# Another order of ScalarE's steps in an RWKV-7 decoder trunk

## The edit

ScalarE's order string is another, with one step more in BACK; the final state's copy (SOP) becomes a step of its own behind the output copy (R). DENSE takes pieces 7 and 8 together in phase 5, piece 9 in phase 7 and piece 10 in phase 9. The square root of the group norm moves behind one more yield in FRONT. VectorE takes piece 8 in phase 6 in place of 7. No instruction is added or left out.

```diff
--- before.py
+++ after.py
@@ -389,15 +389,15 @@
 
 
         ORDER = {"pe": "FDBDFBFDBFBDFFBDFBDFBDFBDFBDFBDBBDBD", "dve": "FBFDFDBDBDFBFFFBDFBDFBDFBDDFBDFBBBDBD",
-                 "act": "FBDFBDFDBFBDDFFBFBFDBFBDDFBDFBDBBBDD"}
+                 "act": "DFBDFBDFDBFBDFFBDDFBFBDFBFBDDFBBBBDDB"}
         TAIL = {"pe": ("UFUBBUUFUBFUUFBUBFUBUUFUUFBUFUBUBUUFUBUUBUUBUFBUFU",
                        "BNUNBBBNBBNBBUNBUBUBBB",
                        "UNUUUUNUUNNN"),
                 "dve": ("UUFBUUUBFUBUFUUBFFBFUFUBUUFUBFUBUUUUFBBUUBUUBFUUUFB",
                         "NBBBBUNUBNBNBBNBBBBBU",
                         "UUUUUNUUNNNUUUUUUN"),
-                "act": ("UUFUUBUBFUUFUUBBBUBFUFUBUUBUBFUUFUFUUBUBUUFUUFUFBBUUU",
-                        "NBUBBNBBBNBNBBBNBUBB",
+                "act": ("UUFUUBUBFUUFUUBBBUBFUFUBUUBUBFUUFUFUUBUBUUFUUFUFBBBUUU",
+                        "NBUBBNBBBNBNBBBNBUBBB",
                         "NUUUUUUUNUUUUNUNN")}
 
         def weave(order, program, *parts, units=None):
@@ -1358,7 +1358,7 @@
                         z.nact.done(act.activation(z.YT, z.YT, ACT.Sqrt), "sd")
 
                 if part == DENSE:
-                    slots = {0: 2, 1: 3, 2: 4, 3: 5, 4: 6, 5: 7, 7: 8, 9: 9, 11: 10}
+                    slots = {0: [2], 1: [3], 2: [4], 3: [5], 4: [6], 5: [7, 8], 7: [9], 9: [10]}
                     for ph in range(PHASES[DENSE]):
                         if ph == 4:
                             act.wait_ge(pc_used, p * PIECES + 7)
@@ -1380,8 +1380,8 @@
                             act.wait_ge(pc_used, p * PIECES + 12)
                             await_step(z.dve, "bonv", -1)
                             z.dact.done(act.activation(z.V, D1[:, 0:T], ACT.Copy), "v")
-                        if ph in slots:
-                            piece_hi(p, slots[ph])
+                        for j in slots.get(ph, []):
+                            piece_hi(p, j)
                         yield
                     return
 
@@ -1413,8 +1413,8 @@
                         act.activation(flat(z.TOK[:, t, :, :]), (PA, PB)[t][:, :], ACT.Copy)
                     act.activation(flat(z.TS[:, 0:2, :]), PC[:, T:T + 2 * HN], ACT.Copy)
                     z.act.done(act.activation(z.TS[:, 2, :], PC[:, T + 2 * HN:T + 3 * HN], ACT.Copy, scale=HIGH), "tok")
+                    yield
                     norm("sd")
-                    yield
                     yield
                     yield
                 for lv in LEVELS[part]:
@@ -1812,7 +1813,7 @@
                                                              op1=ALU.add), "done")
 
                 if part == DENSE:
-                    slots = {0: 2, 1: 3, 2: 4, 3: 5, 4: 6, 5: 7, 7: 8, 10: 9, 11: 10}
+                    slots = {0: 2, 1: 3, 2: 4, 3: 5, 4: 6, 5: 7, 6: 8, 10: 9, 11: 10}
                     for ph in range(PHASES[DENSE]):
                         if ph in slots:
                             piece_lo(p, slots[ph])
```

## What the kernel has to compute

```python
r, k, v = xr @ w_r, xk @ w_k, xv @ w_v
decay = exp(-exp(w_log))              # w_log from a low-rank product
a = sigmoid(a0 + (xa @ a1) @ a2)
kk = k * k_k; kk = kk / max(norm(kk per head), 1e-12)
k = k * (1 + (a - 1) * k_a)
for t in steps:                       # S is 64 x 64 per head
    S = S * decay_t + (S @ -kk_t) (kk_t * a_t)^T + v_t k_t^T
    y_t = S @ r_t
y = group_norm(y) * gn_g + gn_b + bonus
out = (y * g) @ w_o
```

## Where the time went without the edit

| what | value |
|---|---|
| time, median of 3 runs | 2794.18 us (2793.92 to 2798.11) |
| profiled execution: its time, its span | 2801.08 us, 2799.5 us |
| busy over the span: TensorE, VectorE, ScalarE | 2623.6, 1563.0, 1147.4 us |
| DMA | 379.29 MB, mean 135 GB/s |

### Profiler output for the unedited kernel

One profiled execution on the slowest core, in us unless ns is written; L12 is line 12 of the kernel. 1 busy time (PEld: TensorE's weight loads), 2 busy tenths in 40 slices (PEclk: granted clock), 3 DMA queues, 4 the chain that ended last, 5 costly groups with the idle time before them and its releaser, 6 DMA issues.

```text
span 2799.5 us, 56335 instructions
## 1 busy us (share of the span) xinstructions
PE 2623.6 (94%) x23289; PEld 2502.9 (89%) x23289; DVE 1563.0 (56%) x2331; ACT 1147.4 (41%) x1660; POOL 142.2 (5%) x211
## 2 busy tenths in 40 slices
PE   7988888888889889999999999978999999999997
PEld 6977777777778889999999999967999999999997
DVE  6876666666675564444444444487444444444446
ACT  4564454454453353333333333345333333333334
POOL 1000110110100100000000000000000000000000
PEclk9999999999999999999999999989999999999999
DMA  7522222222233665555665555633555566555563
GB/s 228 152 79 62 70 69 64 69 73 61 67 90 93 187 156 165 165 165 145 165 186 165 165 165 145 166 116 91 165 165 165 148 166 182 165 165 166 147 165 96
DMA packets 707050, 379.29 MB, mean 135 GB/s; under 512 B 16023, under 2 KB 699191, under 8 KB 706711
## 3 DMA queue, kind: packets, MB, share of 16 engines
q1 hardware_dynamic: 701040, 363.42, 46.7%
q0 software_dynamic: 5792, 13.34, 1.9%
q10 hardware_dynamic: 70, 0.39, 0.1%
HBM read 367.28 MB, written 10.62 MB: 135 GB/s over the span
## 4 chain that ended last, share of the span: by engine, by line
PE 76%; DVE 14%; ACT 6%; issue 2%; DMA 1%; DVEq 0%; SPq 0%; POOL 0%; ACTq 0%
PE PS L708 23%; PE PS L709 23%; PE PS L710 22%; PE PS L870 3%; DVE WL L1676 2%; DVE PL L1778 1%; ACT WH L1245 1%; ACT PH L1338 1%; DVE TM L1808 1%; DVE XL L1918 1%; ACT L1378 1%; DVE TM L1684 1%; DVE ML L1691 1%; ACT L1358 1%; DVE TM L1821 1%
## 5 line engine op out<-in xcount | busy, mean ns | idle before, releaser
L1676 DVE TENSOR_TENSOR WL<-RAW,WH 128x2048 fp32r<-128x2048 f32 (+1 forms) x325 | 658.7, 2027 | 762.9 <-ACT WH L1245 762.9
L708 PE MATMUL PS<-MH,WH 128*128 128x288 f32 (+1 forms) x3152 | 932.9, 296 | 25.6 <-DVE ML L2078 11.8
L709 PE MATMUL PS<-ML,WH 128*128 128x288 f32 (+1 forms) x3152 | 934.5, 296 | 0.0
L710 PE MATMUL PS<-MH,WL 128*128 128x288 f32 (+1 forms) x3152 | 933.6, 296 | 0.0
L1245 ACT ACTIVATE WH<-RAW 128x2048 fp32r<-128x2048 f32 (+1 forms) x325 | 553.3, 1702 | 822.5 <-PE PS L710 808.4
L708 PEld LDWEIGHTS PS<-MH,WH 128*128 128x128 f32 (+1 forms) x3152 | 596.2, 189 | 31.7 <-issue 20.1
L709 PEld LDWEIGHTS PS<-ML,WH 128*128 128x128 f32 (+1 forms) x3152 | 596.4, 189 | 0.2
L710 PEld LDWEIGHTS PS<-MH,WL 128*128 128x128 f32 (+1 forms) x3152 | 595.7, 189 | 0.0
L709 PE MATMUL PS<-HL,WH 128*128 128x288 f32 x1408 | 415.3, 295 | 0.0
L710 PE MATMUL PS<-HH,WL 128*128 128x288 f32 x1408 | 415.0, 295 | 0.0
L708 PE MATMUL PS<-HH,WH 128*128 128x288 f32 x1408 | 413.4, 294 | 0.0
(11 more groups left out here) (304 smaller groups left out, 2725.0 us busy)
## 6 DMA issues: line engine op xcount, KB each, us to landing
RAW<-in_ffn_w_in SPq DMA_DIRECT2D x176, 1024.0 KB, 5.7
RAW<-in_ffn_w_down SPq DMA_DIRECT2D x128, 704.0 KB, 4.8
RAW<-in_rw_wr SPq DMA_DIRECT2D x16, 1024.0 KB, 6.1
PR<-in_rw_wk SPq DMA_DIRECT2D x64, 256.0 KB, 2.8
PR<-in_rw_wv SPq DMA_DIRECT2D x64, 256.0 KB, 2.8
PR<-in_rw_wo SPq DMA_DIRECT2D x64, 256.0 KB, 3.3
S0N<-in_state_wkv POOLq DMA_DIRECT2D x64, 64.0 KB, 2.4
out<-SOS POOLq DMA_DIRECT2D x64, 64.0 KB, 2.4
```

What stands on the lines that cost most here:

```text
L708: pe.matmul(out, wh, xh, start=first, stop=False)
L709: pe.matmul(out, wh, xl, start=False, stop=False)
L710: return pe.matmul(out, wl, xh, start=False, stop=last)
L1676: dve.tensor_tensor(WL[0:rows, j % 2, 0:n], RAW[0:rows, j, 0:n], WH[0:rows, j % 2, 0:n].bitcast(F32), ALU.subtract).then_inc(lo_ready, 1)
```

## Timing with the edit

Change in run time: -3.0%.

The changed kernel takes 2711.37 us (median of four runs, 2710.42 to 2712.6) where the kernel before took 2795.01 us: a ratio of 0.9699, 95% interval 0.9682 to 0.9716, 84 us less. The prediction named the right side and the right place, but 2772 us and at least 2750; the gain is nearly four times the 22 us that were forecast.

A forecast was written before the change was run, and what follows sets the result against it. The prediction bounded the gain by TensorE's idle time, 4.8 us per turn of about 41 us; a third, 1.5 us, over fifteen turns gave 2794 - 22 = 2772 us, range 2750 to 2793 us.

The forecast's parts named there:

- the 22 us that were forecast: Walk through the sixteen pairs of heads: 15 turns at 1.5 us each, taking 2794 us to 2772 us.
- Where and how it acts: Walk through the pairs: rounding ahead of the MV copy lets VectorE start its subtraction and masks up to 2 us earlier.
- A third of the idle time, 1.5 us a turn: Each turn of about 41 us: of TensorE's 4.8 idle us, a third, about 1.5 us, was estimated to come back.
- VectorE waits partly on TensorE anyway: Each turn: most of VectorE's 10.6 us of waiting for rounded pieces was expected not to come back.
- TensorE has 36 us of work in a turn: Each turn of about 41 us: TensorE's work, given as a reason why most of VectorE's 10.6 us stays.
- can only be part of those 4.8 us: Each turn: no engine loses work, so the gain was limited to part of TensorE's 4.8 us of idle time.
- The number of turns: Walk through the sixteen pairs: fifteen turns run in the new order; the tail changes by one step only.
- The way to the other side: ScalarE stops at slots TensorE still reads, delaying copies: TensorE held some 0.5 us more per turn, about 2802 us; slower 0.10.

## Afterwards

### Why the prediction was right in kind and far too small

The main cause of the 84 us: in the kernel before, VectorE stood still for 10.7 us (95.2 x 41.78 / 370) in every turn over a pair of heads, behind weight pieces that ScalarE had not yet rounded, because copies and table loads stood ahead of them on ScalarE, and most of those copies were waiting for TensorE; the work that TensorE waited for next stood behind those pieces on VectorE. The changed order of ScalarE's steps ends these waits (95.2 us in a stretch of 370 us, then none), TensorE's idle time in the stretch falls from 43.5 to 10.0 us, its clock stays up, and a turn takes 36.05 us in place of 41.78.

- *Where and how it acts: right.* The prediction looked for the gain in TensorE's idle time in the walk through the pairs, and named the chain: ScalarE waits for TensorE, rounds late, VectorE stands still, TensorE waits for masks and transposes. Putting the square root and the final state's copy back, and leaving only the order of the pieces changed, gave the full gain (ratio 0.9694 against 0.9699); the square root and the copy alone gave 0.9981. The Trainium skill ("TensorE: Matmul & The Clock Gate", Architectural detail: the array is 16× 32×32, not 1× 128×128) says that ScalarE and VectorE take their instructions strictly first in, first out; the trace agrees, VectorE having waited 2.19 us at piece 5 (the sixth of a pair's nine) with masks behind it whose products were done.

- *"A third of the idle time, 1.5 us a turn": the step that failed.* The prediction took TensorE to be idle for 4.8 us a turn, held that VectorE waits partly on TensorE anyway, and let only a third of it come back. The profile before said otherwise, had its lines been summed: TensorE's waits for VectorE were 16.4 us for transposes, 15.9 us for level products and 11.0 us for states, 43.3 of the 43.5 idle us of the stretch. Nearly all idle time of TensorE was VectorE's lateness. Per turn TensorE's idle time fell from 5.0 to 1.0 us, so 4.0 us came back, not 1.5. With ScalarE's first steps put back, so that pieces 4 and 5 came late again, 2.0 us of waiting for transposes returned in each turn, and the kernel took 2747 us. With VectorE reordered and ScalarE untouched, TensorE's waits for transposes and level products went to none, and the kernel took 2757 us; its one turn with the clock up took 36.81 us, close to the 36.05 us of the changed kernel. So it is mainly VectorE's standing still that counts, and not how early ScalarE is in itself.

- *"TensorE has 36 us of work in a turn", so that the gain "can only be part of those 4.8 us": the bound that did not hold.* The work was taken as fixed, and the clock was put at nothing. By the windows over the 13 turns, before and then after:

```profile
268.00:791.00 523.00, 460.53 (x6537) 388.34 (x6537) 358.02 (x878) 262.06 (x596) 71.64 (x117) 0.96 0.25 69
```

```profile
256.00:704.00 448.00, 436.03 (x6465) 371.15 (x6465) 355.73 (x871) 256.79 (x585) 69.11 (x113) 1.00 0.28 79
```

  523 / 41.78 = 12.52 turns before and 448 / 36.05 = 12.43 after: TensorE's busy time in a turn falls from 36.8 to 35.1 us for the same matmuls. That is 1.7 us a turn on top of the 4.0 us of idle time, and together they are the 5.7 us by which a turn is shorter, more than the bound. How much the clock did can be read from the kernel before alone. The waits of TensorE's matmuls are the same in each of its 13 turns (1.8 us for transposes, 1.8 for level products, 1.2 for states), but in four the clock stayed at 1.00, and these took 40.36 to 40.57 us; in the other nine it fell, and they took 41.70 to 43.50 us. Two turns that follow each other:

```profile
479.71:521.58 41.87, 36.81 (x523) 30.96 (x523) 28.54 (x70) 20.61 (x49) 5.52 (x9) 0.96 0.27 74
521.58:561.94 40.36, 35.31 (x523) 29.78 (x523) 28.41 (x70) 20.61 (x48) 5.51 (x9) 1.00 0.24 64
```

  The four took 40.47 us in the mean: the falls cost 1.3 us of the mean turn of 41.78 us, and the other 4.4 us, down to 36.05, came with the end of the waits. One such fall came after a gap near the end of a turn (us; the same columns as above, the clock third from the end):

```profile
348.00:350.00 2.00, 0.78 (x17) 0.54 (x16) 1.57 (x7) 0.35 (x1) 0.00 (x0) 1.00 0.00 0
350.00:352.00 2.00, 1.88 (x18) 1.49 (x19) 1.14 (x4) 0.10 (x1) 0.00 (x0) 0.63 0.01 4
352.00:354.00 2.00, 2.00 (x11) 1.60 (x11) 0.00 (x0) 0.46 (x3) 0.00 (x0) 0.50 0.48 139
```

  TensorE is busy for 0.78 of 2 us, and in the next slices the mean granted clock is 0.63 and then 0.50, the lower of its two levels, 1.2 GHz. The Trainium skill (the same page, What's actually happening) knows the two levels; the trace agrees. The Trainium skill also describes a kernel whose clock goes up and down because TensorE is idle for short moments between groups of matmuls (the same page, A second HAM failure mode: psum-queue depth-cycling). The kernel before shows the same, 0.50 and 1.00 by turns, though its idle moments come from waits for VectorE and not, as on that page, with the cycling of PSUM banks. After the change the clock is 1.00 in the whole stretch.

- *The number of turns: right.* Fifteen turns run in the new order. Thirteen gained 13 x 5.73 = 74.5 us, and the first two 76.55 - 64.17 = 12.4 us; with 0.7 us ahead of them that is the 87.6 us by which the last pair's copy of V, a step near the end of its part of the work, comes earlier. Fifteen times 1.5 us was wrong by the 1.5.

- *The way to the other side: there, and harmless.* ScalarE does stop at slots that TensorE still reads, 5.9 us in the stretch of 370 us, and 1.3 us for pieces that have not landed. Nobody waits for it: VectorE took every piece in the stretch without a wait.

- *The pieces do not add up.* Taking pieces 8, 9 and 10 in earlier phases, alone, gave 0.9918 of the time before; everything but that gave 0.9695, the whole gain, with VectorE still standing 1.5 us a turn at piece 10. At 36.05 us a turn TensorE is busy 97% of the time, and a wait that does not reach it is free.

What stays open: why the clock falls in one turn and not in another with the same waits; no run shows what decides it. Piece 7 was never put back alone, with pieces 4 and 5 early, so its own price was not measured.

### What to carry to other kernels

Sum the waits of the engine that bounds the stage by the engine it waits for, and follow that engine's own idle time one step further: where nearly all idle time of the bounding engine is waiting for one other engine, and that engine stands still for a third in a fixed order, moving the third engine's independent work ahead of its own waits can return nearly all of it. Work that nothing holds back (here a rounding whose slot is free, or nearly so) goes ahead of copies that wait. Once the bounding engine no longer waits, further shortening of such waits brings nothing.

### What the runs showed of the hardware

Short gaps of TensorE can cost twice. Before, no wait of TensorE's matmuls in the walk through the pairs (330 to 700 us) was longer than 1.8 us, and yet the clock was under 1.00 in 20 of 190 slices of 2 us (260 to 640 us), down to 0.50; in the changed kernel in none. With VectorE reordered instead, TensorE was idle only 16.7 us of 370, less than half of before, but the mean clock was lower than before, 0.94 against 0.96: behind the one wait that stayed, 1.5 us ahead of the states' product, the clock fell in twelve of thirteen turns, which took 38.4 to 39.1 us; in the thirteenth it did not, and that turn took 36.81 us.

The same waits do not always bring a fall: the clock fell in nine of 13 turns before, and in seven of 13 with ScalarE's first steps put back, though within each kernel TensorE's waits were the same in every turn. With only 0.8 us of waiting in a turn, in the changed kernel, it fell in none.

In the kernel before, a matmul of 128x288 took 0.40 us at the head of a group ahead of a gap, and 0.61 us at the head of the group behind it, where the clock had fallen:

```profile
347.04 0.40 PE L708 MATMUL PS<-MH,PH 128*128 128x288 f32 x1
...
351.55 0.61 PE L708 MATMUL PS<-MH,PH 128*128 128x288 f32 x1
```
